# Projection input rows in five places, loaded four tiles ahead; a 96-element pad in the route stage

### What does this kernel compute?

```
# per row h of 2064 rows
z = h @ w_in                                  # 1024 -> 1472 columns
q_a, kv_a, k_pe, q_g, k_g, v_g = split(z)
q  = rmsnorm(q_a) @ w_q_b ; rope on the last 64 of every head
kv = rmsnorm(kv_a) @ w_kv_b ; k_rot = rope(k_pe)
qg, kg = axial_rope(rmsnorm(q_g)), axial_rope(rmsnorm(k_g)) ; vg = v_g
... attention over all rows, for 4 + 4 heads ...
h1 = layernorm(ALPHA * h + rmsnorm(o) @ w_o)  # 1024 -> 1024, the route stage
logits = h1 @ w_router + b_router ; top 4 of 32 experts
... the experts' gated layers, residual, norm ...
```

### What was edited?

In the projection the input rows get five places in place of two: the two of `ht`, and 1024 elements in each of rows 5, 6 and 7 of the raw weights `w2r`. Each has its own semaphore. The load of tile n+4 is issued where that of tile n+2 was; the loads of tiles 2, 3 and 4 are issued together in the first turn, behind a wait for the last split of the weights. Before the attention's keys are loaded into the same memory, the last transposes of input rows are waited for. In the route stage an unused tensor of 96 elements per partition is put ahead of `oTh`, `oTl`, `hT` and what follows them.

```diff
@@ project_stage
-    P.ht = sb("ht", [128, 2, 1024])
+    ht = sb("ht", [128, 2, 1024])
@@
+    P.ht = [ht[:, 0], ht[:, 1]] + [w2r[:, k, 0:1024] for k in (5, 6, 7)]
@@
-    P.htld = [Loads(nc, f"p_ht{i}") for i in range(2)]
+    P.htld = [Loads(nc, f"p_ht{i}") for i in range(5)]
@@ project_sync, load(n)
-        if n >= 2:
-            sp.wait_ge(*filled(P, ("x", n - 2, 1)))
-        sp.dma_start(P.ht[0:r, n % 2], P.h0d[t * 128:t * 128 + r, :]).then_inc(*P.htld[n % 2].more())
+        if n == 2:
+            sp.wait_ge(*P.v.at("w2", 7))
+        if n >= 5:
+            sp.wait_ge(*filled(P, ("x", n - 5, 1)))
+        sp.dma_start(P.ht[n % 5][0:r], P.h0d[t * 128:t * 128 + r, :]).then_inc(*P.htld[n % 5].more())
@@ project_sync, the loop over tiles
-        if n < 2:
-            load(n + 2)
+        if n == 0:
             sp.wait_ge(*P.v.at("w2", 3))
         sp.dma_start(P.rp[:, n % 2], A["rope"][t]).then_inc(*P.rpld[n % 2].more())
-        if n >= 2:
-            load(n + 2)
+        for k in range(2, 5) if n == 0 else (n + 4,):
+            load(k)
         if n == NT - 1:
             sp.wait_ge(*P.v.at("w2", 7))
+            sp.wait_ge(*filled(P, ("x", n, 1)))
             sp.wait_ge(P.ktst.sem, 32 * n)
@@ project_pe, turn(n)
-        pe.wait_ge(P.htld[n % 2].sem, 16 * (n // 2 + 1))
+        pe.wait_ge(P.htld[n % 5].sem, 16 * (n // 5 + 1))
@@
-                t = pe.transpose(p[:, k * 128:k * 128 + r], P.ht[0:r, n % 2, (4 * hf + k) * 128:(4 * hf + k + 1) * 128],
+                t = pe.transpose(p[:, k * 128:k * 128 + r], P.ht[n % 5][0:r, (4 * hf + k) * 128:(4 * hf + k + 1) * 128],
@@ route_stage
     P.idf = sb("idf", [128, 16, 4])
+    sb("even", [128, 96])
     P.oTh = sb("oTh", [128, 2, 8, 128], F32R)
```

### Where does the old version spend its time?

How to read it: one execution, slowest core, us unless ns; L and a number is a source line. 1 busy time by engine, 2 the same in 40 slices (tenths; PEclk the granted TensorE clock), 3 DMA queues, 4 the chain that set the end, 5 groups by cost and what they waited for, 6 DMA issues and landing times. The chain is left out here.

```text
span 5780.7 us, 94453 instructions
## 1 busy us (share of the span) xinstructions
PE 5423.5 (94%) x31472; PEld 4871.6 (84%) x31473; DVE 3583.2 (62%) x6639; ACT 2612.9 (45%) x5152; POOL 819.5 (14%) x611
## 2 busy tenths in 40 slices
PE   8999989889799999998969999999999999999993
PEld 7777767778699999997758899999999889899893
DVE  6667757333466667776765645655656645467767
ACT  3444421333455556664423533443545534356554
POOL 1101125322100000001540100010101100010103
PEclk9999999999899999999979999999999999999997
DMA  3333244445411111102424644554657635466666
GB/s 141 114 117 105 82 141 148 123 123 147 146 59 59 50 33 42 69 8 82 146 90 139 226 145 152 186 167 149 207 171 233 229 116 173 140 216 236 241 219 227
DMA packets 260438, 809.25 MB, mean 140 GB/s; under 512 B 22305, under 2 KB 168449, under 8 KB 224513
## 3 DMA queue, kind: packets, MB, share of 16 engines
q1 hardware_dynamic: 230352, 717.05, 35.6%
q0 software_dynamic: 27536, 84.88, 6.7%
q10 hardware_dynamic: 2336, 4.45, 0.2%
HBM read 662.84 MB, written 143.47 MB: 139 GB/s over the span
## 5 line engine op out<-in xcount | busy, mean ns | idle before, releaser
L2635 ACT CAST e_wh<-r_raw 128x1024 fp32r (+1 forms) x770 | 791.6, 1044 | 1049.1 <-ACTq L2348 1047.8
L2719 DVE TENSOR_TENSOR e_wl<-r_raw,e_wh 128x1024 fp32r<-128x1024 f32 x770 | 930.1, 1222 | 513.9 <-DVEq L2348 509.9
L2568 PE MATMUL ps<-e_hT,e_wl 128*128 128x192 f32 (+4 forms) x4096 | 1219.6, 298 | 0.0
L2563 PE MATMUL ps<-e_hT,e_wh 128*128 128x256 f32 (+3 forms) x2816 | 900.2, 320 | 11.6 <-PEq L2348 11.6
L2567 PE MATMUL ps<-e_hT,e_wh 128*128 128x256 f32 (+3 forms) x2816 | 899.1, 319 | 0.0
L2568 PEld LDWEIGHTS ps<-e_hT,e_wl 128*128 128x128 f32 x4096 | 779.0, 190 | 13.1
L2563 PEld LDWEIGHTS ps<-e_hT,e_wh 128*128 128x128 f32 x2816 | 534.5, 190 | 27.2 <-issue 13.5
L2567 PEld LDWEIGHTS ps<-e_hT,e_wh 128*128 128x128 f32 x2816 | 534.6, 190 | 13.4
L2589 PE MATMUL ps<-e_wh,e_aTh 128*128 128x512 f32 x1248 | 504.2, 404 | 5.0 <-PEq L2348 4.7
L1743 PE MATMUL ps<-a_PT,a_V 128*128 128x256 f32 (+1 forms) x3264 | 504.0, 294 | 0.2 <-DVE a_PT L1828 0.2
L1788 ACT CAST a_PT<-ps 128x512 fp32r<-128x512 f32 x512 | 288.0, 588 | 465.4 <-PE ps L1728 465.4
(11 more groups left out here) (368 smaller groups left out, 9561.9 us busy)
## 6 DMA issues: line engine op xcount, KB each, us to landing
r_raw<-in_wgu SPq DMA_DIRECT2D x130, 2048.0 KB
r_raw<-in_wdn SPq DMA_DIRECT2D x64, 2048.0 KB
m_raw<-in_w SPq DMA_DIRECT2D x56, 1024.0 KB, 4.8
qTd<-p_qt SPq DMA_DIRECT2D x32, 640.0 KB, 6.6
e_bd<-in_bdn SPq DMA_DIRECT2D x32, 512.0 KB, 3.9
kTd<-p_kt SPq DMA_DIRECT2D x32, 448.0 KB, 3.7
a_Q<-qTd SPq DMA_DIRECT2D x7, 2048.0 KB, 10.1
a_V<-vd SPq DMA_DIRECT2D x24, 512.0 KB, 4.2
```

Source lines behind the costliest of these rows:

```text
L2563: t = pe.matmul(p[:, 0:v], wh, E.hT[:, 0, k, 0:v], start=(k == 0), stop=False)
L2568: t = pe.matmul(p[:, 0:v], wl, E.hT[:, 0, k, 0:v], start=False, stop=(k == 7))
L2635: act.copy(E.wh[:, h, x], raw[:, 2048 * h + 1024 * i:2048 * h + 1024 * i + 1024]).then_inc(E.hi_full, 1)
L2719: return dve.tensor_tensor(lo, src, hi.bitcast(F32), ALU.subtract)
```

### What were the times without the change?

| what | value |
|---|---|
| time, median of 3 runs | 5771.04 us |
| profiled execution: its own time, its span | 5781.87 us, 5780.7 us |
| TensorE / VectorE / ScalarE / GpSimd busy, share of the span | 94% / 62% / 45% / 14% |
| TensorE busy in 1080 to 1110, 1140 to 1170, 1230 to 1260, 1290 to 1320 us | 24.89, 27.99, 19.80, 27.67 of 30 us |
| granted TensorE clock in the same four stretches | 1.00, 0.94, 0.77, 1.00 |
| projection, start to start of 512-column matmuls | 0.2265 us |
| idle of VectorE before its first subtraction for `hTl`, tiles at 1190, 1343, 1368 us | 0.45, 0.42, 0.64 us |
| L1258 after that subtraction in the tile at 1343 us | TensorE starts it at 1343.92 |

### Did it help?

The edit hardly moved the run time (-0.21%).

The changed kernel takes 5760.66 us (median of 20 runs, 5754.58 to 5774.95), the kernel before 5776.64 us (20 runs, 5766.15 to 5780.82). The ratio is 0.9979, with a 95% interval of 0.9973 to 0.9985: about 12 us less, between 9 and 16. The two medians lie 16.0 us apart and the two means 12.7 us, because the times after fall into two groups and their median lies in the larger, faster one. The profiled execution after took 5774.95 us (span 5773.8), the longest of its 20; the experiment with the pad alone tells why that matters.

What follows compares the result with a forecast made beforehand. It took a closed loop from query stores through rotary load, VectorE and TensorE's products back to stores to bound the projection. Terms of 10.5 and 3.5 us took 5771 to 5757 us, 5740 to 5774 in 8 of 10 cases.

Steps and rivals of the forecast that it cites:

- the wait for the input rows would go but give little: Projection: TensorE's 33.3 us in 13 waits goes almost wholly, but VectorE's 90.4 us of waiting for rotary tables stays.
- Which instruction would hold TensorE next: Projection: the vn product of L1258, taking the bank VectorE's first remainder subtraction frees; it could start 1.2 us sooner.
- One reading on the way: Projection, two other tiles: idle before the subtraction 0.42 and 0.64 us, L1258 following at once, so about 0.5 gained.
- The size of the projection's term: Projection: 0.7 us a tile gained over 15 tiles, 10.5 us in all.
- the prediction's upper bound: Projection: should the tables land sooner too, up to the whole 33 us is to be had.
- The way to a slower kernel: Projection: tighter tiles lengthen every rotary wait from 7.0 to 8.7 us, 26 us over 15, giving 5783 us; slower 0.09.
- The route stage's term: Route stage: matmul intervals shrink from 0.2323 to 0.2265 us; 768 give 4.5 us, 3.5 counted as TensorE also waits.

### Why was the prediction right on the whole, and wrong on the route stage?

The forecast was 5757 us, 14 below a before of 5771 (the median of 3 runs); 5760.66 was measured, and by the ratio 12 us below a before of 5776.64 (20 runs). The 14 us were 10.5 from the projection and 3.5 from the route stage. That the sum came so near is in part luck: the part in the projection measured 13.9 us and the pad in the route stage nothing, and the two misses cancel.

**That the wait for the input rows would go but give little: right, and shown.** TensorE's 33.3 us of waiting for input rows within 360 us of the projection went, and 23.8 us of waiting for VectorE came in its place, since VectorE was still held up 94 us by the rotary tables. The main cause of the small gain is this: two loads, the table and the input rows, are issued one after the other behind the query stores of the tile before, and land 1.3 us apart; both are needed before the tile can go on. Taking only the rows off that place gave 13.9 us (8 to 19), only the tables 5.8 us (0.6 to 11.6), both 45.7 us (36 to 54, with the pad in). The sum of the two single gains is under half of what both gave.

Of the order in which the table and the rows land, the Trainium skill says in "DMA: Bandwidth & Descriptors", under "Queues, rings and completion order", that each DMA engine consumes the descriptors of one queue in ring order, though a later one may finish first. The trace of the kernel before agrees as far as it goes: the table, issued behind the stores at 1180.19 us, released VectorE at 1188.02, and the rows, issued next at 1182.66, released TensorE at 1189.30.

```profile
1177.23 2.86 SPq L1182 DMA_DIRECT2D qTd<-p_qt  x2
1180.19 2.43 SPq L1164 DMA_DIRECT2D w2r<-in_rope  x1
1182.66 1.23 SPq L1153 DMA_DIRECT2D p_ht<-h0d  x1
```

**Which instruction would hold TensorE next: right.** The prediction named the bank that VectorE's first subtraction frees for the vn product (the one that gives the values; the kn product before it gives the keys). In the tile it worked through, it expected that product 1.2 us sooner against the table's landing; it came 1.5 us sooner. One reading on the way was wrong: of two other tiles the prediction said that the product followed the subtraction at once. In the one at 1343 us it did; in the one at 1368 us the subtraction ended at 1369.19 and the product started at 1370.20, behind the kn product.

**The size of the projection's term, 10.5 us: right for the waits, with the clock left out.** The projection part alone measured 13.9 us (8 to 19, so 10.5 lies inside), and its profiled projection was 16.1 us shorter. Of these 16.1 us, 10.3 were idle time of TensorE and 5.8 busy time for the same matmuls. The prediction counted waits and left out the clock: in 320 us of the projection it was granted 0.94 before, 0.97 with this part alone, and 0.99 with the tables loaded ahead too. For the same reason the prediction's upper bound, "up to the whole 33 us", was too low. With the tables loaded ahead too, the projection was 44.1 us shorter in the profile: 32.4 us of idle time went, about the 33 of the bound, and another 11.7 us of busy time with it.

**The way to a slower kernel, longer waits for the tables: it did not come.** The prediction feared that the mean wait would grow from 7.0 us to 8.7. VectorE waited 94.2 us in 14 waits after the change, 6.7 us each.

**The route stage's term, 3.5 us: wrong.** The prediction multiplied a shorter distance between matmuls by their number, and took 1 of 4.5 us off for waiting and nothing for the clock. The distance did shrink, from 0.2323 to 0.2273 us, and the pad's size matters (with 64 elements in place of 96 the median durations stayed at 395 and 393 ns, with 96 they fell to 389). But the pad alone made the kernel no faster: ratio 1.0005, interval 0.9995 to 1.0014. Two things stand against the term. At the full clock a tile of the stage gained only 0.10 of 17.16 us, in part because TensorE then waits longer for VectorE; over 16 tiles that would be 1.6 us. And half of the executions with the pad alone (6 of 12), and 7 of 20 of the changed kernel, ran with a lower mean clock and came out 13 to 15 us later than the others (between the midpoints of the two groups). In one such execution, of the changed kernel, the granted clock fell to half behind the transposes and small router products of a tile and stayed there for about 7 us, with 512-column matmuls 0.43 us apart, and tiles with such a stretch went on to the end of the stage, which took 263.4 us. In one of the other kind, with the pad alone, the same instructions ran at the full clock in tile after tile, and the stage took 253.5 us; without the pad it took 257.9 us.

The Trainium skill, "TensorE: Matmul & The Clock Gate", under "What's actually happening", says that the gate has two states, 1.2 and 2.4 GHz, that the slow one is the default, and that the point of change shifts from run to run because the monitor does not start anew with the kernel. The traces agree on the two states: single microseconds of the stage read 0.50 or 1.00, with mixed values only where it changes (0.70 in the one that starts at 2877 us, 0.50 in the six behind it, 0.89 at 2884). The executions of the changed kernel also differ in their mean clock, 0.970 or 0.971 in 7 and 0.975 or 0.976 in 13; that the monitor's running on is the reason is not shown by these runs.

Stages without the pad lose the clock in some tiles too. In the kernel before, a window of 20 us from 2740 us reads 0.83, and all windows from 2800 to 2960 us read 1.00; with the tables alone loaded ahead and no pad, the last tile with a lowered clock ended at 2846 us and the stage took 261.2 us. With a pad of 64 elements the stage was at the full clock from 2730 us and lost it again for three tiles up to 2921 us. What sets the profile of the changed kernel apart is that its stage does not settle at the full clock. Why some executions settle and others do not is open, and so is whether the pad makes the unsettled course more frequent: its 13 slower executions of 32 stand against one of 9 with the projection part alone. The padded tiles at full clock repeat at 17.06 or 17.07 us and the unpadded ones at 17.16 or 17.17; no run varied the length of the tile to see whether that decides it.

### What carries over to other kernels?

Where two loads are issued back to back behind the same stores and both are needed by the same tile, moving one ahead mostly uncovers the other: look for what lands just before the wait that you remove, and move both. When small gaps go, look at the granted clock beside the waits: here it gave 11.7 us on top of 32.4 us of idle time. A gain of 2% in the distance between matmuls can be worth much less than their number says, where TensorE then waits for another engine (0.10 us of a tile in place of 0.24), and single times should be looked at in order of size, for a median may stand between two groups.

### What did the runs show of the hardware?

- 512-column matmuls of the route stage took 389 ns (0.2273 us start to start) with the 96-element pad, and 393 to 395 ns (0.2323 us) without it or with 64 elements, at the same granted clock of 1.00.
- The changed kernel's times fell in two groups about 13 us apart, with mean granted clocks of 0.975 or 0.976 and 0.970 or 0.971 (13 and 7 of 20 runs).
- 0.82 us of waiting between transposes and sixteen 32-column products was followed by half the clock in the profile of the changed kernel and not in that of the kernel with the pad alone.
- The same 1973 or 1974 matmuls of the projection kept TensorE busy for 363.6 us at a granted clock of 0.95, 360.8 at 0.97 and 352.0 at 0.99.
